# Early loads into free SBUF, square sums beside the additions and a split final store in a one-core decoder trunk

### What is the reference?

```python
for l in range(DEPTH):
    mod = (jax.nn.silu(c) @ p['ada_w'][l] + p['ada_b'][l])[:, None, :]
    sh1, sc1, g1, sh2, sc2, g2 = jnp.split(mod, 6, axis=-1)
    h = _rmsnorm(x, p['norm_mix_g'][l]) * (1.0 + sc1) + sh1
    ...  # l = 0: y = retention and short convolution (w_in, w_out); l = 1: y = HGRN2
    x = x + g1 * y
    h = _rmsnorm(x, p['norm_ffn_g'][l]) * (1.0 + sc2) + sh2
    x = x + g2 * _peer(h, p['peer_wq'][l], p['peer_keys'][l], p['peer_u'][l], p['peer_v'][l])
y = _rmsnorm(x, p['final_norm_g'])
```

### What was edited?

- A new tile `early` of 4 x 4 blocks takes the free SBUF behind x and h. SyncE issues the first 16 conditioning blocks into it with no waits; the ring starts with `ab_in`. GpSimd's tables, which lie in the same SBUF, are requested after the four early groups were used (`ada_full` 16).
- `next_half(0, 1)` moves in GpSimd's program from behind the spill of x to ahead of `peer(0)`.
- At the end of a peer VectorE waits for the two halves of the last block's matmuls apart. TensorE no longer waits for the whole x before the square sums; for norms 2 and 4 they go into bank 0.
- `mean_root` adds EPS in the instruction that divides.
- y is stored by SyncE in four parts, where GpSimd stored it in two.

```diff
-SECTIONS = [("ada0a", 16), ("ab_in", AB_IN), ("ada0b", 32), ("ab_out", OUT), ("wq0", WQ), ("u0", EXP),
+SECTIONS = [("ab_in", AB_IN), ("ada0b", 32), ("ab_out", OUT), ("wq0", WQ), ("u0", EXP),
...
         after_h = base.at
+        early = base.take(4, RING, D_MODEL)
...
+        early_landed = [sem(f"early_landed{g}") for g in range(4)]
...
-            load("ada0a", t["ada_w"][0][0:16])
-            load("ab_in", t["ab_w_in"], "ada0a", 4)
+            for g in range(4):
+                for s in range(RING):
+                    sp.dma_start(early[:, g, s, :], t["ada_w"][0][4 * g + s]).then_inc(early_landed[g], 16)
+            load("ab_in", t["ab_w_in"])
...
             experts(1, "wq1")
+            for c in range(PAIRS):
+                sp.wait_ge(y_ready, c + 1)
+                sp.dma_start(t["y"][:, 2 * c:2 * c + 2], h[:, 2 * c:2 * c + 2]).then_inc(out_done, 16)
+            sp.wait_ge(out_done, 16 * PAIRS)
...
+            pool.wait_ge(ada_full, 16)
             for dst, src in ((cos_t, t["cos"]), (sin_t, t["sin"]), (swap, t["swap"]), (q_decay, t["q_decay"]),
...
                 if l == 0:
-                    next_half(0, 1)
                     with pool.Fori(1, ADA // RING) as g:
...
             next_half(0, 0)
+            next_half(0, 1)
             peer(0)
...
             peer(1)
-            for half in range(2):
-                chunks = slice(4 * half, 4 * half + 4)
-                pool.wait_ge(y_ready, half + 1)
-                pool.dma_start(t["y"][:, chunks], h[:, chunks]).then_inc(out_done, 16)
-            pool.wait_ge(out_done, 32)
...
                 s = product()
-                dve.tensor_scalar(rstd[:], s[:, 0:T], 1.0 / D_MODEL, None, ALU.mult).then_inc(glue_free, 1)
+                if j in (2, 4):
+                    s = ps[:, 0, :]
+                dve.tensor_scalar(rstd[:], s[:, 0:T], 1.0 / D_MODEL, EPS, ALU.mult, ALU.add).then_inc(glue_free, 1)
                 released()
-                dve.tensor_scalar(rstd[:], rstd[:], EPS, None, ALU.add).then_inc(var_ready, 1)
+                dve.sem_inc(var_ready, 1)
...
-                dve.wait_ge(half_done, 2 * (SPLIT[v] + EXP))
                 dve.wait_ge(x_back, 16 * (l + 1))
                 for k in range(KC):
+                    if k % 4 == 0:
+                        dve.wait_ge(half_done, 2 * (SPLIT[v] + EXP) - 1 + k // 4)
                     chained.count()
...
-                if k % 4 == 3:
+                if k % 2:
                     ins.then_inc(y_ready, 1)
...
+                if g < 4:
+                    pe.wait_ge(early_landed[g], 16 * RING)
+                    condition(6 + g % 2, None, early[:, g])
+                else:
+                    condition(6 + g % 2, FIRST["ada0b"] // 4 + g - 4, raw)
...
             def sum_squares(src, j):
 
                 s = bank()
+                if j in (2, 4):
+                    s = ps[:, 0, :]
...
                 section(pe, f"v{l}", expert_out, first=True)
-                pe.wait_ge(x_ready, 2 * l + 2)
```

More of the change, by code:

```diff
@@ L1432, in condition_next, with condition @@
                 ins.then_inc(next_full, 1)
-            def condition(b, group):
+            def condition(b, group, source):
                 for k in range(KC):
-                    if k % 2 == 0:
+                    if source is raw and k % 2 == 0:
                         pe.wait_ge(raw_landed[k // 2], (group + 1) * 16)
                     lo = GROUP * (k % 4)
-                    ins = pe.matmul(ps[lo:lo + GROUP, b, :], cs[:, NS * k:NS * k + GROUP], raw[:, k // 2, ROWS * (k % 2):ROWS * (k % 2) + ROWS],
+                    ins = pe.matmul(ps[lo:lo + GROUP, b, :], cs[:, NS * k:NS * k + GROUP], source[:, k // 2, ROWS * (k % 2):ROWS * (k % 2) + ROWS],
                                     start=k < 4, stop=k >= 4)
@@ L1448, in condition_first @@
                     pe.wait_ge(ada_row, 2 * (g - 1))
-                condition(6 + g % 2, (FIRST["ada0a"] // 4 + g) if g < 4 else (FIRST["ada0b"] // 4 + g - 4))
+                if g < 4:
[3 more added lines that the diff above has]
+                    condition(6 + g % 2, FIRST["ada0b"] // 4 + g - 4, raw)
                 if not start:
```

### What did one profiled run look like?

How to read it: one execution, slowest core, us unless ns; L and a number is a source line. 1 busy time by engine, 2 the same in 40 slices (tenths; PEclk the granted TensorE clock), 3 DMA queues, 4 the chain that set the end, 5 groups by cost and what they waited for, 6 DMA issues and landing times.

```text
span 2570.9 us, 57228 instructions
## 1 busy us (share of the span) xinstructions
PE 2417.1 (94%) x18916; PEld 2285.1 (89%) x18916; DVE 1737.3 (68%) x4066; ACT 1221.8 (48%) x2421; POOL 72.5 (3%) x115
## 2 busy tenths in 40 slices
PE   6996699999999999999979897999999999999996
PEld 3973599999999999999969676999999999999996
DVE  2445447777788866666656656488878886666665
ACT  2521244444555555455546543455555554555453
POOL 1000000000000000000000120000000000000000
PEclk7995899999999999999989767999999999999998
DMA  7553567888655576666635223467775556666662
GB/s 256 161 183 137 189 192 219 261 255 263 183 157 156 170 230 209 211 212 212 209 112 147 76 90 117 139 195 209 204 212 162 153 160 217 213 212 210 210 212 98
DMA packets 182129, 476.47 MB, mean 185 GB/s; under 512 B 20624, under 2 KB 86336, under 8 KB 180896
## 3 DMA queue, kind: packets, MB, share of 16 engines
q1 hardware_dynamic: 169920, 425.80, 55.2%
q0 software_dynamic: 12128, 49.64, 5.2%
HBM read 426.95 MB, written 48.40 MB: 185 GB/s over the span
## 4 chain that ended last, share of the span: by engine, by line
PE 89%; DVE 6%; DMA 2%; ACT 1%; issue 1%; SPq 0%; POOL 0%; DVEq 0%; ACTq 0%; POOLq 0%
PE ps L1387 26%; PE ps L1389 25%; PE ps L1388 25%; PE ps L1703 4%; DMA raw<-in_ada_w 2%; PE ps L1440 1%; PE ps L1430 1%; PE ps L1478 1%; PE ps L1614 1%; PE ps L1598 1%; PE ps L1665 1%; PE ps L1537 1%; PE ps L1529 1%; DVE big L1005 0%; DVE big L838 0%
## 5 line engine op out<-in xcount | busy, mean ns | idle before, releaser
L1387 PE MATMUL ps<-hs,spl 128*128 128x288 f32 x4960 | 1488.8, 300 | 51.2 <-DVE hs L853 31.1
L1388 PE MATMUL ps<-hs,spl 128*128 128x288 f32 x4960 | 1471.2, 297 | 0.0
L1389 PE MATMUL ps<-hs,spl 128*128 128x288 f32 x4960 | 1469.1, 296 | 0.0
L801 DVE TENSOR_TENSOR spl<-raw,spl 128x512 fp32r<-128x512 f32 x1240 | 838.4, 689 | 564.2 <-ACT spl L485 549.9
L485 ACT ACTIVATE spl<-raw 128x512 fp32r<-128x512 f32 x1240 | 776.6, 630 | 724.9 <-PE ps L1389 724.7
L1387 PEld LDWEIGHTS ps<-hs,spl 128*128 128x128 f32 x4960 | 938.6, 189 | 77.6 <-issue 48.5
L1389 PEld LDWEIGHTS ps<-hs,spl 128*128 128x128 f32 x4960 | 941.1, 190 | 0.0
L1388 PEld LDWEIGHTS ps<-hs,spl 128*128 128x128 f32 x4960 | 940.5, 190 | 0.0
L601 ACT ACTIVATE acts<-ps 128x288 f32<-128x288 f32 x256 | 105.2, 411 | 209.6 <-PE ps L1389 209.3
L1275 DVE TENSOR_TENSOR oh<-rstd,choice 128x512 bf16<-128x512 bf16 x432 | 156.8, 418 | 0.0
L1310 DVE TENSOR_TENSOR acts<-acts,big 128x288 f32<-128x288 f32 x256 | 115.4, 452 | 5.2 <-ACT big L605 5.2
(11 more groups left out here) (256 smaller groups left out, 1237.3 us busy)
## 6 DMA issues: line engine op xcount, KB each, us to landing
raw<-in_peer_u SPq DMA_DIRECT2D x256, 512.0 KB, 4.0
raw<-in_peer_v SPq DMA_DIRECT2D x256, 512.0 KB, 3.7
act_spill<-acts SPq DMA_DIRECT2D x256, 144.0 KB, 3.9
acts<-act_spill SPq DMA_DIRECT2D x256, 144.0 KB, 3.3
raw<-in_ada_w SPq DMA_DIRECT2D x48, 512.0 KB, 4.8
oh<-in_ada_w POOLq DMA_DIRECT2D x48, 512.0 KB, 6.2
raw<-in_peer_wq SPq DMA_DIRECT2D x32, 512.0 KB, 3.6
raw<-in_hg_w_in SPq DMA_DIRECT2D x32, 512.0 KB, 3.7
```

Of the source, the lines that this page charges most:

```text
L801: dve.tensor_tensor(spl[:, slot % 2, 1, cols], raw[:, slot, cols], spl[:, slot % 2, 0, cols].bitcast(F32), ALU.subtract).then_inc(low_read ...
L1387: pe.matmul(out, spl[:, slot, 0, cols], high, start=start, stop=False, skip_group_check=True)
L1388: pe.matmul(out, spl[:, slot, 0, cols], low, start=False, stop=False, skip_group_check=True)
L1389: return pe.matmul(out, spl[:, slot, 1, cols], high, start=False, stop=stop, skip_group_check=True)
```

### How long did it take before?

| What | Before |
|---|---|
| median of the runs | 2571.88 us |
| profiled execution, own time | 2572.54 us |
| its span | 2570.9 us |
| PE busy | 2417.1 us (94%) |
| DVE busy | 1737.3 us (68%) |
| ACT busy | 1221.8 us (48%) |
| mean granted TensorE clock | 0.941 |
| chain that ended last: PE | 89% |
| chain: DVE | 6% |
| chain: DMA | 2%, of `raw<-in_ada_w` |

### What was expected?

TensorE was taken to bound nearly the whole span, so time off the chain of waits counts in full. Five terms, 7.5 + 10.5 + 12 + 1.2 + 2 = 33 us saved, gave 2539 us, range 2531 to 2550.

### Faster or slower?

The kernel now needs 1.5% less time.

The changed kernel takes 2532.81 us (median, 2526.57 to 2541.21), beside 2573.84 us before (2570.82 to 2579.12; a fourth run joins the three of the table above) in the same series: a ratio of 0.985 with a 95% interval of 0.9832 to 0.9868, or 41 us less. The profiled execution took 2541.21 us, with a span of 2539.6 us; it is the slowest of the four.

The account below looks back on a forecast made before the run.

Parts of the forecast that it names:

- the start: First conditioning, until its end: loads moving back to back would end it near 39 us in place of 46.7, 7.5 us gained.
- the next layer's block: Before the first peer: the moved request lands during ab_out, so TensorE's 7.24 us wait goes and sums end 10.5 us earlier.
- the final store: End of the kernel: GpSimd's store leaves about 2 us after its data; storing from SyncE should save 2 us.
- still has to do: First conditioning, behind the last block's landing near 26 us: TensorE's sixteen matmul records (5.6 us) plus turns, put at 13 us.
- four squares on ScalarE: Square sums before the first peer: four squares would bound them, with the sums ending near 298.5 us.
- The peers' ends: Behind both peers: fewer square sums after the last addition and additions starting 1.6 us earlier, 6 us each, 12 together.
- the norms: At four norms: the separate EPS addition of 0.32 us goes, 1.2 us in all.
- A lower granted clock: Rival over TensorE's 2,417 busy us: 1.5% less clock returns 36 us, giving 2575; no own chance, slower overall 0.02.
- x and the constants held up behind the sixteen loads: Rival at the start: delayed x and constants hold up in-order TensorE; a smaller loss, called likelier, without size or own chance.

### Why was the prediction right?

The forecast was 2539 us (2531 to 2550), from a sum of 33 us; the kernel takes 2532.81 us, 41 us less than before. The direction and the sign of all five terms held. Three terms were sized too small (the start, the next layer's block and the final store), and the reason given for the last was wrong. The median lies 1.8 us above the lower end of the range, and executions of the changed kernel differ by 14.6 us, so that it came out inside is in part luck.

**The main cause.** TensorE stood still, or worked through a backlog, in four places, and the change empties them. In the profiles the way to the first matmul of `ab_in`, the first layer's input projection, became 10.8 us shorter (53.9 to 43.1). The way from the last matmul of its output projection, `ab_out`, to the end of the next square sums became 11.9 us shorter (17.8 to 5.9), and the two ways from a peer's last matmul to the end of its sums 5.8 and 6.5 us. With 3.7 us at the final store and 0.3 us at each of four norms these are 39.9 us, close to the 41 of the medians. Undoing parts brings them back. With the tables requested at once, as before, and the sixteen destinations kept, the first conditioning ended 9.9 us later and the kernel took 6.7 us more. With the moved request put back alone its stretch took 16.3 us again and the kernel 8.5 us more. With TensorE's wait for the whole x put back alone the two sums' stretches grew by 9.4 us and the kernel by 6.2. The sizes rest on the stretches; the intervals of these medians overlap that of the changed kernel.

**The start: forecast 7.5 us, measured 10.8.** The first conditioning ended 11.7 us earlier, and 0.9 us were lost again before `ab_in`. The step that failed is what TensorE "still has to do" behind the last block, put at 13 us with sixteen matmul records in 5.6 us at the slow clock. The landing was about right (26 forecast, 27.7 measured), but only 7.3 us followed. TensorE had done the first three of the four groups of blocks and was waiting; one group (2.82 us), the turns to columns (3.53 us) and the last columns (0.75 us) were left. Nor was 5.6 us the price of sixteen records at the slow clock: with early destinations and the tables at once they took 3.64 us at a granted clock of 0.50, the same as in the row of 5.6 us. The reason given was half right as well: the forecast named the ring's slots first and the tables second. With the ring kept and the tables late the first conditioning ended at 38.3 us, with early destinations and the tables at once at 44.9, before at 46.7. Moving 3.3 MB of tables out of the way is 8.4 us of the 11.7; the new destinations add 3 to 6 once the tables are gone.

**The next layer's block: forecast 10.5 us, measured 11.9.** The wait was as described: a transfer of 7.24 us requested too late, with the conditioning and the sums queued behind it in TensorE's order. What should bound the rest was not: the forecast named four squares on ScalarE, but once the first square (0.69 us) was there, TensorE's sixteen matmuls ran without a pause and set the end. They took 4.13 us, where 6.23 stood before. The granted clock in them was 1.00, that is 2.4 GHz throughout; before, behind 7.24 us in which TensorE stood still, it was 0.66, that is 1.2 GHz for the larger part.

**The peers' ends: forecast 12 us, measured 12.3; the norms: 1.2 and 1.2.** The forecast left one square (0.7 us) and four of the sixteen records of square sums (1.7 us) behind the last addition, and let the additions start 1.6 us earlier. These terms were sums of rows, and they held: 0.69 and 1.25 us remain. The earlier start of the additions and the EPS instruction were not undone by themselves.

**The final store: forecast 2 us, measured 3.7.** The forecast took it that GpSimd's store leaves about 2 us after its data. That reading was wrong: in the timeline before, the eight final products end at 2564.63 us (2561.11 + 3.52), and GpSimd's last request starts 0.3 us later.

```profile
2561.11 3.52 DVE L1367 SCALAR_TENSOR_TENSOR big<-big,small,rstd 128x288 f32<-128x288 f32 x8
...
2564.93 0.53 POOL L471 DMA_DIRECT2D out_y<-big  x1 [1.19 <-DVE big L1367]
```

With SyncE storing in two parts the end was 3.2 us behind the last product, with four parts 2.5, before 6.3, so 3.1 of the 3.7 us come from the engine that stores. Most of that, 2.5 us, is a DRAIN instruction (2.52 us) that closes GpSimd's program: before, it ran behind the landed store, up to the end of the span, and with SyncE storing it runs some 390 us before the end.

**The rivals.** A lower granted clock, the strongest way to no gain, did not come: the mean rose from 0.941 in the profile before to between 0.947 and 0.954 in four executions. The faster of them have the higher clock: 2526.57 us at 0.954, 2541.21 at 0.947. In the profiled one, the slowest, retention and HGRN2 took 7.6 us longer than before. In a second trace, of a kernel that differs only in the final store, they were 1.3 and 0.1 us shorter than before. Nor were x and the constants held up behind the sixteen loads: the first square of x starts at 11.44 us, before at 11.54.

### What carries over to other kernels?

Where a start is bound by transfers, first ask which bytes nobody needs yet: moving later the 3.3 MB needed only after 100 us did more than sixteen destinations for the urgent ones (8.4 us alone, beside 1.8). On an engine that works in order, look for a load whose request sits behind an unrelated wait: it costs its transfer and what is queued behind it, here 10 to 12 us for one moved line. At the end of a program, see which engine waits for the last store: what closes that engine's program comes behind it. When executions differ by 15 us, judge parts of a change by stretches laid beside each other, and compare the stretches that the change does not touch to see what the clock did.

### What was not expected of the hardware?

A GpSimd request held VectorE. The late tables are now requested while VectorE prepares the first norm. From the changed kernel's timeline:

```profile
36.28 1.71 POOL L413 DMA_DIRECT2D big<-in_state_conv  x1
36.83 1.16 DVE L835 TENSOR_SCALAR amp<-mod 128x80 f32<-128x80 f32 x1
```

VectorE's instruction takes 0.20 us before, and here it ends at 37.99 us, just when the request ends. All five traces with late tables show it: a TENSOR_SCALAR of VectorE that starts inside this request ends with it or within 0.1 us of its end. With TensorE's wait for x put back the next norm instruction was the one hit, 1.58 us instead of 0.41. With the tables requested at once the instruction took 0.19 us, and the way from the last columns to ab_in's first matmul stayed at 7.2 us; in the five traces with late tables it is 8.1 to 8.4. So late tables give back about 1 us. The Trainium skill, SBUF — State Buffer, in Terms, says of the port pair that VectorE and GpSimd share that it is an exclusive lock, held for a whole instruction, with the loser blocked; the two ends at 37.99 us agree with that, though no run here shows the port itself.

The end behind a store depends on which engine waits for it. Before, the last packet of y was done at about 2567.6 us and the span ended at 2570.9, 3.3 us later, 2.52 us of it in GpSimd's closing DRAIN; with SyncE storing in the same two parts the span ended about 0.7 us after the last packet. What GpSimd's DRAIN waits for the traces do not show; it took 7 to 8 us where it ran in the middle of the second peer.

SyncE's later issues were slower: the first eleven of the sixteen early requests take 0.39 to 0.57 us each, the next four on the chain 1.09 to 1.54:

```profile
5.99 0.48 SPq L385
6.51 1.21 SPq L385
7.76 1.54 SPq L385
9.34 1.20 SPq L385
10.59 1.09 SPq L385
```

It seems to have cost nothing here: from 3 us on the engines moved 351 to 446 GB/s in every slice until the last block landed at 27.7 us. Why they slowed no run shows.
